# A mixture-of-experts layer: the first gathered products, the places of tokens, and the queue of the last fetches

### What is the reference?

```python
D_MODEL = 1024; SEQ = 256; DEC_BATCH = 8; DEC_SEQ = 4; DEPTH = 1
N_EXPERTS = 64; TOP_K = 8; N_EXPERT_GROUPS = 8; TOPK_GROUPS = 4; D_EXPERT = 256; D_SHARED = 256

def moe_ffn(h, w_router, router_bias, w_gate, w_up, w_down, ws_gate, ws_up, ws_down):
    ...
    scores = jax.nn.sigmoid(jnp.dot(x.astype(jnp.float32), w_router.astype(jnp.float32)))
    ...
    gates = jnp.zeros((t, N_EXPERTS), jnp.float32).at[rows, idx].set(wts).astype(x.dtype)

    def expert_step(acc, ew):
        wg, wu, wd, g = ew
        hid = jax.nn.silu(x @ wg) * (x @ wu)
        return acc + (g[:, None] * (hid @ wd)).astype(acc.dtype), None

    routed, _ = lax.scan(expert_step, jnp.zeros_like(x), (w_gate, w_up, w_down, gates.T))
    shared = (jax.nn.silu(x @ ws_gate) * (x @ ws_up)) @ ws_down
    return (routed + shared).reshape(*lead, D_MODEL)

def decoder_layer(x, c, pos, ...):
    ...
    x = x + g_m * (jnp.concatenate([ya, yb, yc], axis=-1) @ w_out)
    h = rms_norm(x, norm_ffn_g) * (1 + sc_f) + sh_f
    x = x + g_f * moe_ffn(h, w_router, router_bias, w_gate, w_up, w_down, ws_gate, ws_up, ws_down)
    return x, na, nb, nc
```

### What does the change do?

Step 0's gather is transposed, and its gate and up products are made, after three of the eight shared down chunks; chunk 3 follows them and chunks 4 to 7 stand ahead of step 0's down product. The down half of slot 0's next load is asked for after the gate and up halves of the following step's loads. For parts of 32 and 64 places the ranks of an expert's tokens are dealt out over the places: place 8e + i gets rank i(w/8) + e, w being the width, so that neighbouring places hold far-apart ranks. The fetches for the end (`xE`, the rows of the gate, the final norm's gain) move from SyncE's queue, behind all weights, to ScalarE's. At the end, VectorE adds step L - 1's chunks before it makes the low part of that step's output, the sequence masks are made earlier, and the gate's small product stands inside the last gate and up products.

```diff
--- before.py
+++ after.py
@@ -47,6 +47,7 @@
 BIG = 1e30
 HALF = 64
 QUART = 32
+GROUP = 8
 FIXED = 5
 CAPS = ((224,) * 1 + (160,) * 3 + (128,) * 2 + (96,) * 6 + (64,) * 15 + (32,) * 32)
 POS = len(CAPS)
@@ -212,7 +213,7 @@
     j.add("order", 4, "dve")
     j.add("su1", 6, "dve")
     for c in range(C):
-        j.add(f"sd{c}", (0, 7, 4)[c % 3], "act")
+        j.add(f"sd{c}", (7, 4, 5, 6)[c % 4], "act")
     return j
 
 
@@ -256,6 +257,7 @@
         hidg = at(192.375, "hidg", [P, F])
         pick = at(193.375, "pick", [TT, NT, P], F32R)
         t_iota = at(194.875, "t_iota", [P, T])
+        spread_of = {QUART: at(198.5, "spread_quart", [TT, QUART]), HALF: at(198.625, "spread_half", [TT, HALF])}
         hidT = at(197.5, "hidT", [P, FC, P])
         gcol = at(202.5625, "gcol", [TT, NT, 10], F32R)
         slot_v = at(202.6875, "slot_v", [P, 8, 2])
@@ -565,6 +567,7 @@
             load_d(LOADS[5])
             sp.wait_ge(tab_ready, 1)
             started = LOADS[:EARLY]
+            held = []
             for step in STEPS_L:
                 new = []
                 for h in step:
@@ -577,17 +580,17 @@
                     elif load.after >= 0:
                         sp.wait_ge(gu_full, load.after + 1)
                     load_gu(load)
-                for load in new:
+                if any(load.follows_shared for load in new):
+                    held = new
+                    continue
+                for load in held + new:
                     if load.follows_shared:
                         sp.wait_ge(psum_full, J.full(f"sd{C - 1}"))
                     elif load.after >= 0:
                         sp.wait_ge(y_full, load.after + 1)
                     load_d(load)
-            sp.wait_ge(y_full, early_last + 1)
-            sp.dma_start(gf_sb[0:N_SEQ_ALL, :], gf_keep).then_inc(gf_in, 16)
-            sp.dma_start(gf_sb[N_SEQ_ALL:N_SEQ_ALL + 1, :], b_ada[:, 5 * D:6 * D]).then_inc(gf_in, 16)
-            sp.dma_start(xE[:, :, :], x_keep).then_inc(x_back, 16)
-            sp.dma_start(g_bc[:, :], final_norm_g.rearrange("(o d) -> o d", o=1).broadcast_to([TT, D])).then_inc(g_bc_in, 16)
+                if new:
+                    held = []
             yp, ys = y_prompt[0], y_sample.rearrange("b t d -> (b t) d")
             for a in range(2):
                 sp.wait_ge(y_made, a + 1)
@@ -831,27 +834,41 @@
                                      ACT.Copy).then_inc(xg_done, 1)
 
             nc.scalar.activation(sil_sh[:, 1, :], ready("sg1")[:, 0:T], ACT.Silu).then_inc(act_read, 1)
-            for c in range(C):
+
+            def take_shared(c):
                 nc.scalar.activation(acc[:, c, :], ready(f"sd{c}")[:, 0:T], ACT.Copy).then_inc(act_read, 1)
-                if c == C // 2:
-                    copy_x(0)
+
+            copy_x(0)
+            for c in range(3):
+                take_shared(c)
 
             for s in range(L):
                 act.wait_ge(gu_full, s + 1)
                 if s:
                     act.wait_ge(hid_done, s)
                 nc.scalar.activation(silg[:, :], gu_ps[:, 0, 0:F], ACT.Silu).then_inc(silg_done, 1)
+                if s == 0:
+                    take_shared(3)
                 act.wait_ge(ht_full, s + 1)
                 nc.scalar.activation(hidT[:, :, :], gu_ps[:, 0, 0:F].rearrange("p (f j) -> p f j", f=FC),
                                      ACT.Copy).then_inc(hidT_done, 1)
                 if s + 1 < NSTEP:
                     copy_x(s + 1)
+                if s == 0:
+                    for c in range(4, C):
+                        take_shared(c)
                 act.wait_ge(y_full, s + 1)
                 act.wait_ge(idx_done, 6 * s + 6)
                 if s >= RING:
                     act.wait_ge(down_full, events(s + 1))
                 nc.scalar.activation(y_hi[s % RING][:, :], y_ps[:, :], ACT.Copy, scale=slot_v[:, s % 8, 1:2])\
                     .then_inc(y_hi_done, 1)
+                if s == early_last:
+                    act.dma_start(xE[:, :, :], x_keep).then_inc(x_back, 16)
+                    act.dma_start(gf_sb[0:N_SEQ_ALL, :], gf_keep).then_inc(gf_in, 16)
+                    act.dma_start(gf_sb[N_SEQ_ALL:N_SEQ_ALL + 1, :], b_ada[:, 5 * D:6 * D]).then_inc(gf_in, 16)
+                    act.dma_start(g_bc[:, :], final_norm_g.rearrange("(o d) -> o d", o=1).broadcast_to([TT, D])
+                                  ).then_inc(g_bc_in, 16)
 
             def overflow_act():
 
@@ -891,14 +908,14 @@
             overflow_act()
             act.wait_ge(seq_full, 1)
             nc.scalar.activation(seq_hotT[:, :], bank[1][0:N_SEQ_ALL + 1, 0:P], ACT.Copy).then_inc(seq_copied, 1)
+            act.wait_ge(gf_full, 1)
+            nc.scalar.activation(gf_slot[:, :], gu_ps[:, 2:4, :].rearrange("p b n -> p (b n)"), ACT.Copy).then_inc(gf_copied, 1)
             act.wait_ge(gu_full, L + 1)
             act.wait_ge(hid_done, L)
             nc.scalar.activation(silg[:, :], gu_ps[:, 0, 0:F], ACT.Silu).then_inc(silg_done, 1)
             act.wait_ge(ht_full, L + 1)
             nc.scalar.activation(hidT[:, :, :], gu_ps[:, 0, 0:F].rearrange("p (f j) -> p f j", f=FC),
                                  ACT.Copy).then_inc(hidT_done, 1)
-            act.wait_ge(gf_full, 1)
-            nc.scalar.activation(gf_slot[:, :], gu_ps[:, 2:4, :].rearrange("p b n -> p (b n)"), ACT.Copy).then_inc(gf_copied, 1)
             nc.scalar.activation(dum[:, 1:2], ones[0:1, 0:1], ACT.Sqrt)
             for i in range(len(TILES)):
                 copy_tile(i)
@@ -1246,7 +1263,10 @@
             nc.vector.tensor_tensor(gate2[:, :, :, 1], gates[:, :, :], gate2[:, :, :, 0].bitcast(F32), ALU.subtract)\
                 .then_inc(vstep, 1)
             nc.vector.tensor_scalar(e_mat[:, :], ones[0:E, :], col[0:E, 6:7], None, ALU.mult).then_inc(vstep, 1)
-            steps[0] += 2
+            for width, table in spread_of.items():
+                nc.vector.tensor_copy(table[:, :].rearrange("t (e i) -> t i e", i=GROUP),
+                                      place[0:TT, 0:width].rearrange("t (i e) -> t i e", i=GROUP)).then_inc(vstep, 1)
+            steps[0] += 4
             dve.wait_ge(vstep, steps[0])
 
             ps = ready("rank")
@@ -1275,8 +1295,9 @@
                 else:
                     e = expert_of(dve, part.load)
                     mine, gate = rankm[:, :, bass.ds(e, 1)], gate2[:, :, bass.ds(e, 1), :].rearrange("p a e g -> p a (e g)")
+                ranks = spread_of.get(width, place)[0:TT, 0:width]
                 nc.vector.scalar_tensor_tensor(
-                    pick[:, :, h * width:(h + 1) * width], place[0:TT, 0:width].unsqueeze(1).broadcast_to([TT, NT, width]),
+                    pick[:, :, h * width:(h + 1) * width], ranks.unsqueeze(1).broadcast_to([TT, NT, width]),
                     first, mine.broadcast_to([TT, NT, width]), ALU.add, ALU.is_equal).then_inc(pick_done, 4 // n)
                 nc.vector.tensor_copy(gcol[:, :, g:g + 2], gate).then_inc(pick_done, 4 // n)
 
@@ -1334,6 +1355,7 @@
             shared_product(1)
             take_index(1)
             prepare(2)
+            product(0)
             take_index(2)
             prepare(3)
 
@@ -1391,9 +1413,23 @@
                     dve.wait_ge(acc_added, n - C + 1)
                 nc.vector.tensor_tensor(acc[:, c, :], scat_bank(n), acc[:, c, :], ALU.add).then_inc(acc_added, 1)
 
-            dve.wait_ge(act_read, J.read(f"sd{C - 1}"))
+            def sequence_of_slots():
+
+                nc.vector.memset(seq_ge[:, 0:1], 1.0).then_inc(seq_step, 1)
+                nc.vector.memset(seq_ge[:, N_SEQ_ALL:N_SEQ_ALL + 1], 0.0).then_inc(seq_step, 1)
+                nc.vector.memset(seq_hot[:, N_SEQ_ALL:N_SEQ_ALL + 1], 1.0).then_inc(seq_step, 1)
+                dve.wait_ge(idx_done, 6 * L + 2)
+                nc.vector.tensor_scalar(seq_ge[:, 1:N_SEQ_ALL], t_iota[:, SEQ:T].rearrange("p (b l) -> p b l", l=STEPS)[:, :, 0],
+                                        slot_v[:, L % 8, 0:1], None, ALU.is_le).then_inc(seq_step, 1)
+                dve.wait_ge(seq_step, 4)
+                nc.vector.tensor_tensor(seq_hot[:, 0:N_SEQ_ALL], seq_ge[:, 0:N_SEQ_ALL], seq_ge[:, 1:N_SEQ_ALL + 1],
+                                        ALU.subtract).then_inc(seq_step, 1)
+
             for s in range(L):
-                product(s)
+                if s:
+                    product(s)
+                if s == 2:
+                    dve.wait_ge(act_read, J.read(f"sd{C - 1}"))
                 if s >= 2:
                     for i, c in enumerate(parts_of(s)[1]):
                         add_event(events(s) + i, c)
@@ -1404,6 +1440,10 @@
                 if s + 4 < NSTEP:
                     prepare(s + 4)
                 spread(s)
+                if s == L - 1:
+                    sequence_of_slots()
+                    for i, c in enumerate(parts_of(L)[1]):
+                        add_event(events(L) + i, c)
                 add_low(s)
                 if s == OVER_STEP:
```

(66 more changed lines are left out.)

### What did one profiled run look like?

How to read it: one execution, slowest core, us unless ns; L and a number is a source line. 1 busy time by engine, 2 the same in 40 slices (tenths; PEclk the granted TensorE clock), 3 DMA queues, 4 the chain that set the end, 5 groups by cost and what they waited for, 6 DMA issues and landing times.

```text
span 729.8 us, 11064 instructions
## 1 busy us (share of the span) xinstructions
PE 638.2 (87%) x3937; PEld 348.8 (48%) x3937; DVE 299.2 (41%) x884; ACT 147.9 (20%) x253; POOL 73.9 (10%) x109
## 2 busy tenths in 40 slices
PE   4689998998899999979989999999696889399592
PEld 3367775775763455534435544544343344146231
DVE  2439947447513334353324443443323223023245
ACT  3141113205322112211112121211111012012023
POOL 2001313701011000100000100010000001000000
PEclk9799999999899999999999999999899899699687
DMA  8999762967959999999999999999999999999502
GB/s 278 398 405 398 289 231 99 397 247 319 375 193 386 418 420 419 419 420 401 420 418 420 421 408 412 421 415 420 419 420 419 421 419 419 420 418 422 193 1 65
DMA packets 49242, 260.87 MB, mean 357 GB/s; under 512 B 6741, under 2 KB 12529, under 8 KB 24339
## 3 DMA queue, kind: packets, MB, share of 16 engines
q1 hardware_dynamic: 42958, 248.77, 84.3%
q0 software_dynamic: 5616, 10.42, 3.9%
q10 hardware_dynamic: 613, 0.97, 0.5%
HBM read 262.68 MB, written 4.16 MB: 366 GB/s over the span
## 4 chain that ended last, share of the span: by engine, by line
PE 59%; DMA 22%; SPq 6%; DVE 4%; ACT 3%; issue 1%; POOL 1%; DVEq 0%; POOLq 0%; ACTq 0%
PE gu_ps L1818 21%; DMA gu_w<-in_w_up 19%; PE y_ps L1850 8%; DMA xE<-x_keep 4%; PE gu_ps L1599 3%; PE bank L1766 3%; PE bank L1599 3%; PE bank L1767 2%; PE y_ps L1599 2%; PE gu_ps L1755 2%; SPq L539 2%; SPq L538 2%; PE y_ps L1653 2%; PE bank L1653 1%; PE y_ps L1697 1%
## 5 line engine op out<-in xcount | busy, mean ns | idle before, releaser
L1818 PE MATMUL gu_ps<-gu_w,xg 128*32 128x512 f32 (+2 forms) x1248 | 216.3, 630 | 41.6 <-DMA gu_w<-in_w_up 41.1
L1818 PEld LDWEIGHTS gu_ps<-gu_w,xg 128*32 128x32 f32 (+2 forms) x1248 | 70.8, 129 | 184.2 <-issue 184.2
L1850 PE MATMUL y_ps<-d_w,hidT 128*32 128x512 f32 (+2 forms) x624 | 105.8, 596 | 0.5 <-ACT hidT L845 0.5
L1227 DVE TENSOR_TENSOR hidg<-silg,gu_ps 128x256 f32<-128x256 f32 x30 | 18.5, 616 | 196.8 <-ACT silg L843 196.8
L1766 PE MATMUL bank<-scat,y_lo 128*128 128x288 f32 x232 | 75.6, 344 | 6.4 <-DVE acc L1392 6.3
L710 POOL DMA_INDIRECT x_rows<-h_rows,slot_i x30 | 32.3, 1077 | 443.4 <-DVE slot_v L1298 439.4
L1392 DVE TENSOR_TENSOR acc<-bank,acc 128x288 f32<-128x288 f32 x120 | 54.7, 457 | 45.7 <-PE bank L1767 33.5
L1767 PE MATMUL bank<-scat,y_hi 128*128 128x288 f32 x232 | 65.5, 298 | 0.0
L1313 DVE SCALAR_TENSOR_TENSOR y_lo<-y_ps,slot_v,y_hi 128x1024 fp32r<-128x1024 f32 x29 | 37.2, 1284 | 53.0 <-ACT y_hi L853 53.0
L853 ACT ACTIVATE y_hi<-y_ps,slot_v 128x1024 fp32r<-128x1024 f32 x29 | 32.3, 1113 | 123.9 <-PE y_ps L1850 123.9
L843 ACT ACTIVATE silg<-gu_ps 128x256 f32<-128x256 f32 x29 | 11.1, 383 | 223.7 <-PE gu_ps L1818 223.7
(11 more groups left out here) (375 smaller groups left out, 607.4 us busy)
## 6 DMA issues: line engine op xcount, KB each, us to landing
gu_w<-in_w_gate SPq DMA_DIRECT2D x64, 1024.0 KB, 15.9
gu_w<-in_w_up SPq DMA_DIRECT2D x64, 1024.0 KB, 21.0
d_w<-in_w_down SPq DMA_DIRECT2D x64, 1024.0 KB, 23.3
ada<-in_w_ada SPq DMA_DIRECT2D x12, 2048.0 KB, 15.6
w_in_sb<-in_w_in SPq DMA_DIRECT2D x1, 4608.0 KB, 27.3
w_out_sb<-in_w_out SPq DMA_DIRECT2D x1, 4096.0 KB, 19.6
w_in_sb<-in_w_in SPq DMA_DIRECT2D x2, 1536.0 KB, 22.9
x_keep<-xT SPq DMA_DIRECT2D x1, 1152.0 KB, 5.2
```

The lines of the kernel that those rows point to most:

```text
L1818: ins = nc.tensor.matmul(gu_ps[rows_of_part[t], 0, :], tokens_of(step, t, k), gu_w[part.slot][:, :, k, :], start=(k == 0), stop=(k == C - 1))
L1850: ins = nc.tensor.matmul(y_ps[rows_of_part[t], cols], hidT[:, f, rows_of_part[t]], d_w[part.slot][:, f, cols], start=(f == 0), stop=(f == ...
```

### How long did it take before?

| | |
|---|---|
| median of 3 runs | 733.05 us (731.5 to 733.25) |
| the profiled execution | 731.51 us, its span 729.8 us |
| PE busy | 638.2 us (87%) |
| DVE busy | 299.2 us (41%) |
| ACT busy | 147.9 us (20%) |
| queue q1 (SyncE's) | 248.77 MB, 84.3% of 16 engines |
| queue q0 (GpSimd's) | 10.42 MB, 3.9% of 16 engines |

### Did it help?

The kernel now needs 0.59% less time.

The changed kernel takes 727.85 us (median; 726.48 to 728.3) where the kernel before takes 732.4 us (731.5 to 733.25): a ratio of 0.9941 with a 95% interval of 0.9924 to 0.9957. It is faster, by some 4.5 us of the 17 us forecast. The profiled execution took 727.9 us, its span 726.2 us.

What follows compares the result with a forecast made beforehand. The prediction took the expert weights' DMA stream to bound the kernel from 220 us on; gains of 2 us (start), 6 us (places) and 9 us (end) sum to 17 us, so 733 - 17 = 716 us, range 706 to 727 us.

Steps and rivals of the forecast that it cites:

- The stream of weights bounds the kernel from 220 us on: From 220 us the expert weights bound the kernel, their DMA rate staying near 420 GB/s until about 678 us.
- The start gains 2 us: At step 0, five shared chunks moved later restart the weights 4.4 us earlier; a held 2.5 us load leaves 2 us.
- Dealing out the tokens evens the engines, 6 us: At the stream's end, dealing tokens over empty places evens DMA engine loads, gaining about 6 of some 10 us.
- The end gains 9 us: From 683.67 us the last step needs 13.7 us instead of 22.5 us, without the residual's wait: 9 us gained.
- The order of the last step: In the last step, eight chunks at 1.46 us and the small product of 1.98 us need 13.7 us.
- The rival for a slower kernel: Step 0's held load and later down product starve the stream, second-queue fetches delay last weights: 738 us; slower, chance 0.04.

### Why the prediction of 716 us was wrong, and where the 4.5 us come from

The main cause of the measured gain is one part of the change: the end's four fetches, the residual's above all, on ScalarE's queue. With only these fetches put back on SyncE's queue the kernel took 734.47 us, 0.34% more than the kernel before, where the changed kernel took 727.85 us, 0.59% less. So that move is worth about 6.8 us. Dealing the tokens out costs some 2 to 3 us of it: with rank order alone put back the kernel took 724.5 us. The new start and the new order of the last step are worth nothing measurable: with each put back alone the kernel took 727.57 and 726.59 us. The parts add up: 6.8 - 2.7 + 0 + 0 = 4.1 us, against 4.3 us by the ratio. Each was priced by putting it back into the changed kernel; the kernel before with the fetches moved alone wasn't run. The traces speak against a part of the new order in the 6.8 us: with the residual late, both orders need 14.0 us from its landing to the transposes of the last step's product.

The forecast of 17 us was 2 us for the new start, 6 us for the dealing and 9 us for the end. The step that failed most is the dealing, 6 us forecast and some 2.7 us lost. The end's 9 us were 6.8 us, and the start's 2 us none.

**The stream of weights bounds the kernel from 220 us on: right.** With no rows gathered (and the routed sum so left out of the output) the kernel took 705.53 us, and what it saved, 22 us, is close to the transfer time of the 9.4 MB left out, 22.5 us at 420 GB/s.

**The start gains 2 us: wrong, it gains none.** The prediction moved five shared chunks behind step 0's gate and up products and counted 4.4 us, less 2.5 us for a down load that is held back and has to be carried later. The gain at step 0 was real, 3.5 us between the changed kernel and the one with the start put back. But the five chunks come back before step 0's down product, so step 1 started 1.7 us later (227.07 against 225.34 us), and with it every request for weights that waits for step 1 or later. By 400 us both kernels had moved the same, 140.40 MB and 140.41 MB: the stream gained nothing. Of the forecast 4.4 us against the kernel before, TensorE's timeline shows only 2.0 us, partly since its profiled execution ran 1.7 us late already in the part ahead of the change. Two rows of the same work in the conv and pool stage, before and then after, show that:

```profile
65.81 3.64 PE L1574 MATMUL y_ps<-ada,cT 128*9 128x256 f32 x64
```

```profile
67.50 3.64 PE L1601 MATMUL y_ps<-ada,cT 128*9 128x256 f32 x64
```

Whoever compares the start of a step in two profiles and leaves this shift out is misled by nearly as much as was forecast. A second cause may be that the shared expert's first products were put ahead of the rank counts, where they wait 2.86 us for ScalarE's copy and push the counts back. Before, then after:

```profile
187.22 0.55 PE L1725 MATMUL bank<-sel,before 96*96 96x64 f32 x2 [2.09 <-ACT h_tok L825]
```

```profile
189.69 3.66 PE L1724 MATMUL y_ps<-hT,gu_w 128*128 128x288 f32 x8 [2.86 <-ACT h_tok L828]
193.18 0.31 PE L1752 MATMUL bank<-sel,before 96*96 96x64 f32 x2
```

The counts came 4.3 us later beyond the shift. Whether the start without this swap would gain anything wasn't tried.

**Dealing out the tokens evens the engines, 6 us: the premise right, the step from it wrong.** The engines do drift apart, which the forecast read from the DMA rate fading at the end, and the gathers cause most of it: the distance between the first and the last engine of a down load around 655 us fell from 15.4 to 4.3 us when no rows were gathered. But the dealing of the change widened it, from 11.8 us in rank order to 15.4 us, and in rank order the last up weights landed 2.2 us earlier (1.7 us without a difference of 0.5 us that stands ahead of all changes), though both kernels had moved 256.83 MB by 680 us. The prediction assumed without any row that the empty places at the end of a part always fall to the same engines, and that neighbouring places share one. Another dealing, with the places turned from part to part, had 11.1 us and took 725.89 us, which these runs can tell neither from rank order nor from the changed kernel. Which engine serves which row isn't settled, and neither is how much of the 2.7 us the clock of the last step gave.

**The end gains 9 us: the direction right, the term too large.** The residual did land early, at 675.6 instead of 692.2 us, and the 4.46 us wait went. The prediction took the last step as bound by nothing else and let it begin at 683.67 us. It left out that all fetches share the DMA engines: 1.6 MB now pass beside weights that used to be ahead of them, 3.8 us of transfers at 420 GB/s. The last up weights landed at 685.5 us, and at 679.9 us with the fetches put back; 1.0 us of that stands ahead of all changes, so 4.7 us is the fetches'. TensorE, ready at 682.1 us, waits 3.61 us for these weights. The clock did most of the rest. Its granted share in 684 to 692 us (in the window view, behind the busy times of the five engines and ahead of the DMA share and GB/s) was 0.57 in the changed kernel and 1.00 in the one in rank order:

```profile
684.00:692.00 8.00, 6.33 (x30) 1.91 (x30) 0.96 (x3) 0.00 (x0) 0.00 (x0) 0.57 0.41 171
```

```profile
684.00:692.00 8.00, 8.00 (x63) 2.81 (x54) 4.91 (x12) 0.27 (x1) 0.00 (x0) 1.00 0.39 157
```

So 16 products took 3.64 us in the one and 1.92 us in the other, after nearly the same idle time (3.61 and 3.60 us). At the higher clock the last step in rank order needs 698.02 - 683.46 = 14.6 us to the transposes of its result:

```profile
698.02 0.44 PE gu_ps L1991 x2
```

From the first product of the last step to the transposes of its result the changed kernel needs 702.73 - 685.67 = 17.1 us, where 13.7 were forecast and 22.5 had been needed. So 2.5 us of the 3.4 us too much is the clock. The forecast had counted all eight chunks at the pace of the higher clock.

**The order of the last step was counted as part of those 9 us, and is worth none.** With the old order put back alone the kernel took 726.59 us, within the noise of the changed one. With the residual early, the old order isn't held by it either. Its last step ends in 15.4 us (686.80 to 702.19 us). The new order begins its products 1.1 us earlier, but its last chunk is made behind the last products, so VectorE must add it and combine it before it can make the product that TensorE waits for:

```profile
700.39 0.46 DVE L1414 TENSOR_TENSOR acc<-bank,acc 128x288 f32<-128x288 f32 x1 [2.32 <-PE bank L1794]
700.88 0.48 DVE L1498 SCALAR_TENSOR_TENSOR xE<-acc,mod,xE 128x256 f32<-128x256 f32 x1
701.29 0.42 DVE L1500 TENSOR_TENSOR tmps<-acc,mod 128x256 f32<-128x256 f32 x1
701.74 0.42 DVE L1502 TENSOR_TENSOR xE<-xE,tmps 128x256 f32<-128x256 f32 x1
702.08 0.59 DVE L1244 TENSOR_TENSOR hidg<-silg,gu_ps 128x256 f32<-128x256 f32 x1
```

That is the 1.38 us for which TensorE waits at 702.73 us, and all of it is VectorE's chain between the last chunk and the product.

**The rival for a slower kernel, a starved stream and late last weights for 738 us,** was half true: the last weights did come later (676.8 us before, 685.5 us after, 1.7 us of it ahead of all changes), but the stream never starved: the DMA share was 1.01 from 220 to 640 us.

### What carries over to other kernels?

Where a stream of loads bounds a kernel, a small fetch that the end needs pays when it goes on a queue of its own, but it is paid for by the loads it overtakes: ask what lands last once it has moved. A DMA rate that fades at the end, as here, can be engines that drifted apart; find its source by leaving transfers out before redistributing them, and don't count on a map from places to engines that no run has shown. Work moved out of a wait ahead of one step is a gain only if it doesn't return ahead of the next step that asks for loads.

### What did the runs show of the hardware?

- A fetch of 1152 KB took 26.50 us on the queue with some 6 MB of weights ahead of it, and 9.7 us on another engine's queue at the same time, while the weights still moved. The Trainium skill, "DMA: Bandwidth & Descriptors", section "Queues, rings and completion order", says that each DMA engine goes round between the queues that have work for it, a packet at a time; by that rule a fetch on a second queue needn't wait for the first queue's loads and delays them instead. The trace agrees, in 9.7 us and in the last up weights, at 679.9 us with the fetches on SyncE's queue and at 685.5 us with them on ScalarE's.
- A place whose index is out of the table isn't free of packets. With no rows gathered, the 28 gathers from 220 to 640 us left 4032 packets of 4 bytes, 144 each: 128 places and, if a gather reports 16 completions as a load does, those. By that count the changed kernel's 30 gathers have 2016 packets of 4 bytes, 1536 of them for skipped places, mostly of 9 ns, beside the 2304 of 4 KB and about 160 ns.
- The drift of the engines doesn't show in their mean share, which was 1.01 from 220 to 640 us in the kernel before and in the changed one, and it grew slowly: 2.0 us for the down load that landed at 252 us and 12.8 us around 655 us in the kernel before. The Trainium skill, "DMA: Bandwidth & Descriptors", section "The descriptor swizzle", gives a map for a transfer to 128 partitions, in which each engine writes two runs of four partitions. Counted by it from the routing, the difference between the most and the least loaded engine would be 150 rows in rank order, 149 dealt and 54 turned; the drifts measured around 655 us, 11.8, 15.4 and 11.1 us, don't follow these counts.
- After the same 3.6 us of idle time the granted clock of the last step's first products was at the lower of its two levels (1.2 GHz) in the changed kernel and at the higher (2.4 GHz) in the one in rank order; with turned places it was at the lower after 2.81 us (16 products in 3.43 us); what else differed in what TensorE did before wasn't isolated.
